# Two PSUM bank pairs for the value sums of the two-map heads, two banks instead of three for scores and for projections, and an even spread of the projections

## The diff under test

The sums of map 0 are in banks 6 and 7 and those of map 1 in banks 4 and 5 in every head. From the first head with two maps on, the ring of scores, `ss` and transposes has banks 0 and 1, and the projections have banks 2 and 3. The credit of 1600 ns that `fill` got at the first value step of each map and block is zero, and the same projections are spread over all steps. The plan now notes which banks are held by a chunk whose `fin` isn't placed yet; where the next chunk would take such a bank, it first places the pending steps, earliest first, until `fin` is among them.

```diff
@@ class Plan
+        self.rings = 3
+        self.held = set()
...
     def rbank(self):
-        b = self.ring % 3
+        b = self.ring % self.rings
         self.ring += 1
         return b
 
     def pbank(self):
         b = self.banks[self.nbank % len(self.banks)]
         self.nbank += 1
+        while b in self.held:
+            i = min(range(len(self.soon)), key=lambda a: self.soon[a][0])
+            self.soon.pop(i)[1]()
         return b
...
             if k == 0:
                 me['ch'] = len(self.qk)
-                self.qk.append((wi, c0, tc, self.pbank(), dst))
+                me['b'] = self.pbank()
+                self.qk.append((wi, c0, tc, me['b'], dst))
+                self.held.add(me['b'])
...
             self.step('ss', me['ch'], self.rbank())
             self.clk += 432
-            self.later(900, lambda: self.step('fin', me['ch']))
+            self.later(900, fin)
+
+        def fin():
+            self.step('fin', me['ch'])
+            self.held.discard(me['b'])
...
         qw = [5, 8, 9, 11, 12, 14, 15, 16]
+        self.ring = 0
+        self.rings = 2
+        self.banks = [2, 3]
+        while self.held:
+            i = min(range(len(self.soon)), key=lambda a: self.soon[a][0])
+            self.soon.pop(i)[1]()
         for h in range(7):
...
     def diff_head(self, h):
-        bnd = 1600.0
+        bnd = 0.0
...
         def O_of(h, m):
-            b0 = (6, 4)[m] if h == 7 else 6
+            b0 = (6, 4)[m]
```

## What the kernel has to compute

```python
u = rms_norm(h, g_attn)
z = u @ w_in                      # 17 column blocks of 256
qa, ka, va, qd, kd, vd = split(z)
qa, ka = rms_norm(qa), rms_norm(ka)          # per 64-wide head
ya = swa_sink_attention(qa, ka, va, ...)     # window 128
qd, kd = rms_norm(qd), rms_norm(kd)          # per 64-wide map
# per head, both maps m = 0, 1, causal:
sc_m = (qd_m @ kd_m.T) / 8 - slope * dist
attn = softmax(sc_0) - lam * softmax(sc_1)
od   = attn @ vd
yd   = rms_norm(od, g_sub) * (1 - lam_init)
h = h + concat(ya, yd) @ w_out
h = h + (silu(rms_norm(h) @ w_gate) * (rms_norm(h) @ w_up)) @ w_down
h = h + sigmoid(rms_norm(h) @ w_ple_gate) * rms_norm(p @ w_ple_proj)
```

## Baseline

| | us |
|---|---|
| median of 3 runs (lowest, highest) | 3346.52 (3344.95, 3349.12) |
| the profiled execution's own time | 3347.42 |
| its span on the slowest core, number 7 | 3345.9 |
| PE busy over the span | 3188.3 (95%) |
| PE busy in 400 to 500 | 94.75 of 100 |
| PE busy in 500 to 600 | 93.32 of 100 |
| PE busy in 600 to 700 | 95.68 of 100 |
| PE busy in 700 to 800 | 90.78 of 100 |
| PE busy in 800 to 900 | 90.94 of 100 |
| PE busy in 900 to 1000 | 85.76 of 100 |

### One profiled run, no edit

How to read it: one execution, slowest core, us unless ns; L and a number is a source line. 1 busy time by engine, 2 the same in 40 slices (tenths; PEclk the granted TensorE clock), 3 DMA queues, 4 the chain that set the end, 5 groups by cost and what they waited for, 6 DMA issues and landing times.

```text
span 3345.9 us, 48705 instructions; the slowest of 8 cores (3333.8 to 3345.9 us)
## 1 busy us (share of the span) xinstructions
PE 3188.3 (95%) x17500; PEld 1570.1 (47%) x17500; DVE 1201.8 (36%) x2159; ACT 945.4 (28%) x1674; POOL 496.5 (15%) x464
## 2 busy tenths in 40 slices
PE   5889899999889999999999999999999999998999
PEld 2445555656454444444444444444444444443444
DVE  6777555555562122222222000122222221000555
ACT  4676566666673330000000011100000001111111
POOL 4412211111112320000000011100000001111333
PEclk8999999999999999999999999999999999999999
DMA  8312110100335874444443866444444437555863
GB/s 216 85 44 46 30 34 21 34 21 21 65 118 151 210 189 79 76 76 76 76 76 68 188 148 147 121 84 76 76 76 76 76 68 146 132 136 115 236 167 109
DMA packets 80696, 333.62 MB, mean 100 GB/s; under 512 B 8304, under 2 KB 16752, under 8 KB 60624
## 3 DMA queue, kind: packets, MB, share of 16 engines
q0 software_dynamic: 24160, 177.68, 30.4%
q1 hardware_dynamic: 56304, 152.83, 14.1%
HBM read 441.04 MB, written 66.58 MB: 152 GB/s over the span
## 4 chain that ended last, share of the span: by engine, by line
PE 83%; DVE 6%; issue 3%; DMA 3%; ACT 2%; SPq 1%; POOL 0%; DVEq 0%; ACTq 0%; POOLq 0%
PE psall L735 18%; PE psall L752 18%; PE psall L766 17%; PE psall L700 7%; PE psall L565 6%; PE psall L784 6%; PE psall L650 3%; PE psall L632 3%; PE psall L585 2%; DMA arena<-w_down 2%; DVE arena L997 1%; DMA arena<-xT 1%; PE psall L801 1%; SPq L1452 1%; DMA arena<-hbuf 1%
## 5 line engine op out<-in xcount | busy, mean ns | idle before, releaser
L735 PE MATMUL psall<-arena 128*128 128x512 bf16 x2816 | 622.1, 379 | 0.0
L752 PE MATMUL psall<-arena 128*128 128x512 bf16 x2816 | 622.1, 379 | 0.0
L766 PE MATMUL psall<-arena 128*128 128x512 bf16 x2816 | 610.3, 380 | 6.8 <-DMA arena<-w_down 6.8
L565 PE MATMUL psall<-arena 128*128 128x512 bf16 x1600 | 478.6, 382 | 10.9 <-DVE arena L997 9.6
L766 PEld LDWEIGHTS psall<-arena 128*128 128x128 bf16 x2816 | 275.7, 98 | 341.0 <-issue 10.5
L752 PEld LDWEIGHTS psall<-arena 128*128 128x128 bf16 x2816 | 275.6, 98 | 332.5 <-issue 0.6
L735 PEld LDWEIGHTS psall<-arena 128*128 128x128 bf16 x2816 | 275.5, 98 | 332.3
L923 ACT ACTIVATE arena<-arena 128x512 f32<-128x512 f32 x176 | 110.9, 630 | 1096.0 <-DVE arena L1149 1096.0
L872 ACT ACTIVATE arena<-psall 128x512 bf16<-128x512 f32 (+3 forms) x640 | 316.3, 533 | 182.7 <-PE psall L632 173.5
L1151 DVE TENSOR_TENSOR arena<-psall,arena 128x512 f32<-128x512 f32 x176 | 120.7, 686 | 547.7 <-PE psall L752 547.7
L650 PE MATMUL psall<-arena 128*128 128x129 bf16 x2176 | 226.2, 221 | 25.3 <-DVE arena L1064 22.8
(11 more groups left out here) (148 smaller groups left out, 2445.0 us busy)
## 6 DMA issues: line engine op xcount, KB each, us to landing
arena<-w_gate POOLq DMA_DIRECT2D x44, 1024.0 KB, 9.2
arena<-w_up POOLq DMA_DIRECT2D x44, 1024.0 KB, 9.7
arena<-w_down POOLq DMA_DIRECT2D x32, 1408.0 KB, 12.9
hbuf<-arena SPq DMA_DIRECT2D x64, 512.0 KB, 9.6
arena<-hbuf SPq DMA_DIRECT2D x64, 512.0 KB, 11.6
arena<-w_in POOLq DMA_DIRECT2D x17, 1024.0 KB, 9.8
arena<-xT SPq DMA_DIRECT2D x16, 1024.0 KB, 9.4
arena<-xT SPq DMA_DIRECT2D x32, 512.0 KB, 5.8
```

Of the source, the lines that this page charges most:

```text
L565: mm = pe.matmul(ps[b], lhsT=wB[wi % 3][:, k, c0:c0 + 128], rhs=uT[:, k, tc * 512:tc * 512 + 512], start=k == 0, stop=k == 15)
L735: mm = pe.matmul(ps[gb[t]], lhsT=wg[gi % 2][:, k, (f % 2) * 128:(f % 2) * 128 + 128], rhs=uF[:, k, t * 512:t * 512 + 512], start=k == 0, s ...
L752: mm = pe.matmul(ps[ub[t]], lhsT=wu[gi % 2][:, k, (f % 2) * 128:(f % 2) * 128 + 128], rhs=uF[:, k, t * 512:t * 512 + 512], start=k == 0, s ...
L766: mm = pe.matmul(ps[bb[t]], lhsT=wd[di % 2][:, f, :], rhs=aT[:, f, t * 512:t * 512 + 512], start=f == 0, stop=f == NF - 1)
```

## Forecast, written ahead of the run

The prediction took TensorE to bound the kernel where the change acts: 3346.5 - 10 (O waits) + 10 (scores) + 130 (projections) = 3476 us, put at 3465 us for overlapping waits, between 3385 and 3540.

## On the chip

Change in run time: +4.4%.

The changed kernel took 3492.03 us (median of 4, 3490.06 to 3496.09) against 3346.9 us before: a ratio of 1.0435, 95% interval 1.0417 to 1.0453, or 145 us slower. The profiled execution has a span of 3490.8 us on its slowest core; the mean granted clock of the cores is 0.977 to 0.981, before 0.990 to 0.994. In some executions of a kernel one die runs at a lower clock and some per cent slower; all times here are of the others, of which the experiment with the even spread alone had one in six (3409.24 us; in four of the rest the cores of the undisturbed die spanned 3390.8 to 3408.0 us).

What follows compares the result with a forecast made beforehand.

Steps and rivals of the forecast that it cites:

- TensorE bounds the stage, and waits add to the time: Attention stage: TensorE works through one fixed list, its waits are added to the time; matmuls stay the same, only waits change.
- The length of a stall: Projection chunks: bank free 3.7 us after sums of squares start, needed again after 1.3 us, so TensorE stands about 2.4 us.
- Number and sum: Projections with two banks: stalls behind the normalization in some 54 places of seven heads, 130 us added.
- Two banks for scores: Scores sharing two banks with sums of squares and transposes: 10 us more than the 4.0 us waited with three.
- The second pair for the value sums: First value matmul of a map no longer needs the previous map's O: a gain of 10 us.
- The strongest way to the other side: Enough work before a projection bank's next use; only O waits and part of boundary idle go: about 3325 us; faster 0.12.
- the overlap of these three: Whole sum: some stalls overlap waits of before, so the forecast was 3465 us instead of 3476.

## Review

### Why the prediction was right, and where its terms were off

It forecast 3465 us, between 3385 and 3540; the change made the kernel 145 us slower, 3492.03 us. The way, the main cause and its mechanism were right. That the time is so near is in part luck, since terms that were too large, too small and missing cancelled, as the end of this part adds up. The main cause is that a projection chunk's PSUM bank is taken again before it is free: with two banks instead of three, TensorE stood for 90.3 us in 51 places behind the step that normalizes the previous chunk out of its bank (one place, 0.7 us, before), and the idle times let the granted clock fall to 0.94 in this stage. With only the projections cut to two banks and the rest nearly as before, the kernel took 3449.43 us, 100 us more than before. With all banks as changed, but the sums of squares placed 1.5 us sooner after their chunk, it took 3408.3 us, 59 us more than before instead of 145, and the wait for those banks was 16.3 us.

- **TensorE bounds the stage, and waits add to the time: right.** The matmuls stayed the same and the stage went from 638.0 to 777.7 us.
- **The length of a stall: right for the long ones.** The prediction took 3.7 us from the start of the sums of squares to the end of the normalization, 1.3 us of work in between, and so 2.4 us. In one stall read in the trace these are 3.7 us and 2.58 us.
- **Number and sum: 54 places and 130 us; there were 51 and 90.3 us.** The mean stall was 1.77 us (90.3 / 51) and not 2.4: the prediction worked the interval out once for all chunks, while in the trace the work between the sums of squares and the stall goes from 1.2 us to over 3 us, and the stalls from 3.2 us down to 0.3.
- **The clock: not foreseen.** The matmuls were in flight some 53 us longer in the stage (639.43 us on a core with nearly all records, 585.99 before). A granted clock of 0.94 over 777.7 us instead of 0.99 over 638.0, with time at half speed counted half as lost, is about 47 less 6, an estimate of 40 us of these; the other 13 fit the short stops of the scores. That the clock follows from stalls is shown by the kernel with earlier sums of squares: 0.98 at 16.3 us of stalls. How much it falls for which stall stays open: with two banks for the projections alone it was 0.96 at 89.2 us of the same stalls. So where the prediction had 130 us, there were 90 us of stalls and some 40 us of clock, a sum that is near by luck.
- **Two banks for scores: 10 us was too little.** Alone they cost 45 us (3394.22 us). Scores wait for an exponential or for a logarithm that holds a bank of their ring. The prediction started from 4.0 us of waits, those for the exponential alone; all waits of the scores were 9.2 us before and 41.8 with two banks. By estimate, some 20 us of the price are in stops too short to show as idle time of the matmuls.
- **The second pair for the value sums: 10 us gained was too little, but what it replaced was worth more.** In the changed kernel it gives 28 us (3521.35 without it). Taking away the fill at the boundaries, which had hidden these waits with one pair, costs 60 us by itself (3409.24 us, one execution). The prediction only said that the loss of that fill would cost something, and gave it no term of its own.
- **The strongest way to the other side** was a list with enough work between the sums of squares and the next use of their bank. The list comes near it only once the sums come earlier (16.3 us of stalls are left), and even then the kernel is 59 us slower than before.

In sum, beside what the prediction had for each: two banks for projections 100 us (130), two for scores 45 (10), the spread 60 (nothing), the overlap of these three 32 less (11 less, for all overlap), the second pair 28 back (10 back). The last two are differences, of the kernel with the three but one pair (173 us more than before) and of the changed one, so that these add up to 145 us is no check. The errors, 30 and 18 and 21 us one way, 35 and 60 the other, leave 26 us, about what the forecast of 3465 us was off.

### What to carry to other kernels

Before a PSUM bank is moved from one use to another, work out for each use how long a bank is held after its last matmul, through every step to the read that frees it, and how much work the list has before it is needed again; the holder with the longest chain off TensorE must not lose a bank. Here, by estimate, a projection's bank is held for about 9 us after its last matmul (5.1 us of delay by the plan's clock and 3.7 us of chain), and O's only for the reciprocal and one scaling, which 1.6 us of other matmuls had covered but for 24.4 us in the whole stage, without any bank. If a bank has to go, shorten its chain first: starting the chain 1.5 us sooner took the loss here from 145 to 59 us. And matmuls that were placed to cover a wait are worth what that wait would cost: taking them away from the boundaries cost 60 us with all banks as before.

### What the runs showed of the hardware

Where TensorE stalled for 1.4 to 3.0 us some ten us apart (six times between 524 and 580 us), its granted clock went down and up. In 545 to 550 us PE was busy 2.42 of 5 us, and the 5 us after it had a granted clock of 0.66, although PE was busy in all of them; 2.41 of 5 us in 575 to 580 were followed by 1.00. Matmuls of 512 columns started 0.43 us apart at the lower level (1.2 GHz) and 0.22 us apart at the higher (2.4 GHz). Over the stage that was worth, by estimate, 40 us beside 90 us of stalls.

Busy time of the matmul row hides short stops: with two banks for scores the kernel was 45 us slower while the listed waits of the stage grew by 18 us; the idle places ahead of the weight loads (206 instead of 50) show the others.
